# The attention of a hybrid decoder layer: the sink as a score column, the masking operation's minimum as bias, and probabilities scaled by GpSimd

## The chip, the core and the metric

The kernel runs on one core of one Trainium2 chip. Its work is spread over TensorE (PE in the profile; PEld are its weight loads), VectorE (DVE), ScalarE (ACT), GpSimd (POOL) and SyncE (SP), which run side by side and meet only at semaphores. The metric is the time of one execution on the device, in microseconds.

## The reference

One decoder layer on 1024 tokens of width 1024. What matters here is its attention: 16 query heads and 2 key heads of width 64, in blocks of 128 queries, each of which sees its own block of keys and the one before, with a causal window of 128. Every head has a learned sink, a score that takes part in the softmax and is then dropped. Beside it stands a causal pooling of a 512 wide branch.

```python
scores = einsum('bnqhgd,bnkhd->bnhgqk', qb, kb) * HEAD_DIM ** -0.5
scores = where(valid, scores, NEG_INF)
probs  = softmax(concatenate([scores, sink], axis=-1), axis=-1)[..., :-1]
out    = einsum('bnhgqk,bnkhd->bnqhgd', probs, vb)

for g, w in enumerate((2, 4, 8, 16)):        # pooling, four groups of 128 channels
    outs.append((causal sum of the last w rows of u) / count - u)
```

After it come gates, an output projection, a router and 32 experts of which each token takes 4.

## The kernel before

The function mixer computes everything up to the router in two halves (hf) of 512 tokens. In each half TensorE projects the input, queries and keys are rotated, and then comes the attention, written as a software pipeline over 32 units (UNITS). A unit is one block of 128 queries and one pair of heads. Every engine has its own loop over n, in program order, and hands on by semaphores:

- TensorE, lines 649 to 682: in step n the scores of unit n (L656), the four 128x128 transposes of the probabilities of unit n-3 (L667), and the product with the values of unit n-4 (L679). The scores of unit n wait until unit n-2 has been masked, since there are two pairs of score banks. The transposes wait for `scaled`, the product for `pt_evac`.
- VectorE, lines 951 to 978: for unit n, one operation per head that adds the mask to the scores and leaves their maximum (L960), the maximum against the sink (L964) and its negative as bias (L965). For unit n-1 the denominator (L970), its reciprocal (L971) and the product of the 128x512 probabilities with it (L973). For unit n-4 the copy of the attention output out of PSUM (L978).
- ScalarE, lines 513 to 532: for unit n two exponentials of 128x256 with their row sums (L520) and two of one column for the sinks (L525). For unit n-3 the copy of the transposed probabilities out of PSUM (L532).
- GpSimd, lines 788 to 799: the pooling of the branch, a chain of 22 operations (MIX_POOL_STEPS) that each wait for the one before: 10 shifted additions (L793), 4 divisions by the window (L795), 4 corrections of the first 16 columns (L796), 4 subtractions (L798). A small copy (L799) ends it and sets `hist_done`. It depends on nothing in the attention and nothing in the attention depends on it.

Behind the attention, TensorE multiplies the pooled branch (L685) as soon as `hist_done` stands and the last product has been issued, and then computes gates and branches (L585 to L587).

In the trace the name rows stands for scores, probabilities and transposed probabilities alike, since all three are views of that tile, and gate for the pooling's work space win. st.link waits for the operation it is given before the engine's next one.

## Time and profile before

| | us |
|---|---|
| median of three runs | 2366.23 (2365.34 to 2367.62) |
| the profiled execution | 2366.32 |
| its span | 2364.7 |
| TensorE busy | 2160.7 (91%) |
| VectorE busy | 1576.7 (67%) |
| ScalarE busy | 1256.6 (53%) |
| GpSimd busy | 542.5 (23%) |

The profiled execution took 2366.32 us, 1.6 us more than its span, and lies 0.1 us from the median. Busy shares are means over the whole span. About 1700 us of it are the experts, in which TensorE is busy nearly throughout; the attention fills some 86 us in each half, from about 130 and 542 us on, and there the granted clock of TensorE and the busy engine are others than the mean tells.

### The profile page before, as it was taken

The page shows a single profiled execution, that of the slowest core. Times are in us where ns is not written, and L with a number is a line of the kernel's source. Part 1 is how long each engine was busy: PE and PEld are TensorE (multiplying, and loading weights), DVE is VectorE, ACT ScalarE, POOL GpSimd, SP SyncE. Part 2 cuts the span into 40 slices and gives each one's busy share as a digit, 9 for nine tenths or more (in the row PEclk, how much of TensorE's full clock was granted, in tenths as well). Part 3 has the DMA queues.
Part 4 walks back from the last instruction along what each step waited for, and adds up shares of the span by engine and source line. Part 5 has one row for each costly group of instructions (what it writes and reads, how often), then busy time and mean ns, then how long its engine had stood idle before and what let it go on. Part 6 is the DMA issues. An engine that isn't in the chain of part 4 may idle for free. (4 is left out here: it accounts for less than half of the span.)

```text
span 2364.7 us, 34822 instructions
## 1 busy us (share of the span) xinstructions
PE 2160.7 (91%) x12285; PEld 1643.1 (69%) x12286; DVE 1576.7 (67%) x1799; ACT 1256.6 (53%) x1477; POOL 542.5 (23%) x522
## 2 busy tenths in 40 slices
PE   5978999797899974999999999999999999999993
PEld 4745888574588833777777777777777777777762
DVE  4487334558733354788767687768788987888872
ACT  3257223425722213677655565556667765667753
POOL 1040000034000032233322232323232332333321
PEclk8989999997999966999999999999999999999996
DMA  7210332621033225999887898889999998999965
GB/s 235 84 32 1 94 108 71 214 81 32 1 96 110 95 98 192 354 373 368 305 281 268 295 317 291 274 296 321 319 345 367 369 327 305 316 325 342 366 226 173
DMA packets 224996, 536.03 MB, mean 227 GB/s; under 512 B 27289, under 2 KB 104378, under 8 KB 224874
## 3 DMA queue, kind: packets, MB, share of 16 engines
q1 hardware_dynamic: 199722, 482.42, 57.1%
q0 software_dynamic: 24784, 52.25, 8.7%
q8 instruction: 36, 0.59, 0.1%
q10 hardware_dynamic: 432, 0.59, 0.1%
q14 instruction: 22, 0.18, 0.0%
HBM read 496.29 MB, written 38.92 MB: 226 GB/s over the span
## 5 line engine op out<-in xcount | busy, mean ns | idle before, releaser
L1294 DVE TENSOR_TENSOR w_lo_e<-raw_e,w_hi_e 128x2048 fp32r<-128x2048 f32 x384 | 872.8, 2290 | 250.3 <-ACT w_hi_e L1163 250.3
L1163 ACT ACTIVATE w_hi_e<-raw_e 128x2048 fp32r<-128x2048 f32 x384 | 727.6, 1911 | 101.4 <-PE banks L1414 98.1
L1409 PE MATMUL banks<-w_hi_e,x_hi 128*128 128x512 f32 x1024 | 335.2, 409 | 21.2 <-issue 18.9
L1409 PE MATMUL banks<-w_hi_e,x_lo 128*128 128x512 f32 x1024 | 322.6, 396 | 0.0
L1414 PE MATMUL banks<-w_lo_e,x_hi 128*128 128x512 f32 x1024 | 280.5, 396 | 0.8 <-DVE w_lo_e L1294 0.8
L448 DVE TENSOR_TENSOR w_lo_m<-raw_m,w_hi_m 128x2048 fp32r<-128x2048 f32 (+2 forms) x56 | 118.2, 2110 | 207.6 <-ACT w_hi_m L443 207.2
L1409 PEld LDWEIGHTS banks<-w_hi_e,x_hi 128*128 128x128 f32 x1024 | 183.4, 190 | 72.9 <-issue 31.1
L1414 PEld LDWEIGHTS banks<-w_lo_e,x_hi 128*128 128x128 f32 x1024 | 192.9, 189 | 47.4 <-DVE w_lo_e L1294 3.0
L1409 PEld LDWEIGHTS banks<-w_hi_e,x_lo 128*128 128x128 f32 x1024 | 194.1, 190 | 45.4
L585 PE MATMUL banks<-h_hi,w_hi_m 128*128 128x512 f32 x496 | 203.6, 410 | 17.3 <-DMA bias_rows<-in_pool_scale 13.2
L587 PE MATMUL banks<-h_hi,w_lo_m 128*128 128x512 f32 x496 | 194.5, 392 | 0.0
L586 PE MATMUL banks<-h_lo,w_hi_m 128*128 128x512 f32 x496 | 194.2, 392 | 0.0
L1409 PE MATMUL banks<-w_hi_e,a_hi 128*128 128x512 f32 x512 | 170.1, 413 | 1.6 <-ACT y L1196 1.6
L443 ACT ACTIVATE w_hi_m<-raw_m 128x2048 fp32r<-128x2048 f32 (+2 forms) x56 | 98.6, 1761 | 129.0 <-PE banks L587 118.2
L1409 PE MATMUL banks<-w_hi_e,a_lo 128*128 128x512 f32 x512 | 161.7, 397 | 0.0
L1581 POOL DMA_INDIRECT x_rows<-y_s,entries x32 | 88.8, 2774 | 294.1 <-DMA x_rows<-y,entries 294.1
L1414 PE MATMUL banks<-w_lo_e,a_hi 128*128 128x512 f32 x512 | 140.7, 396 | 0.0
L1167 ACT ACTIVATE x_hi<-banks 128x512 fp32r<-128x512 f32 x66 | 39.5, 599 | 165.1 <-PE banks L1392 165.1
L585 PEld LDWEIGHTS banks<-h_hi,w_hi_m 128*128 128x128 f32 x496 | 93.8, 189 | 43.0 <-DMA bias_rows<-in_pool_scale 13.4
L1409 PEld LDWEIGHTS banks<-w_hi_e,a_lo 128*128 128x128 f32 x512 | 97.0, 190 | 22.9
L1414 PEld LDWEIGHTS banks<-w_lo_e,a_hi 128*128 128x128 f32 x512 | 96.9, 189 | 23.0
L586 PEld LDWEIGHTS banks<-h_lo,w_hi_m 128*128 128x128 f32 x496 | 93.9, 189 | 23.7 <-issue 4.8
(264 smaller groups left out, 3203.6 us busy)
## 6 DMA issues: line engine op xcount, KB each, us to landing
raw_e<-in_w_up SPq DMA_DIRECT2D x256, 1024.0 KB, 11.0
raw_e<-in_w_down SPq DMA_DIRECT2D x128, 1024.0 KB, 11.9
raw_m<-in_w_in SPq DMA_DIRECT2D x34, 512.0 KB, 5.2
raw_m<-in_w_in SPq DMA_DIRECT2D x12, 1024.0 KB, 6.4
xs<-in_x SPq DMA_DIRECT2D x16, 512.0 KB, 6.1
raw_m<-in_w_attn_br SPq DMA_DIRECT2D x16, 512.0 KB, 4.1
raw_m<-in_w_out SPq DMA_DIRECT2D x8, 1024.0 KB, 5.0
raw_m<-in_w_pool_br SPq DMA_DIRECT2D x16, 256.0 KB, 4.4
```

What stands on the lines that cost most here:

```text
L443: nc.scalar.activation(w_hi[:, s % SPLIT, 0:n], raw[:, s % RAW, 0:n], ACT.Copy).then_inc(hi_done, 1)
L448: nc.vector.tensor_tensor(w_lo[:, s % SPLIT, 0:n], raw[:, s % RAW, 0:n], w_hi[:, s % SPLIT, 0:n].bitcast(F32), ALU.subtract).then_inc(lo_d ...
L585: nc.tensor.matmul(to, whi, mhi, start=first and i == 0, stop=False)
L586: nc.tensor.matmul(to, whi, mlo, start=False, stop=False)
L587: ins = nc.tensor.matmul(to, wlo, mhi, start=False, stop=last and i == n - 1)
L1163: nc.scalar.activation(w_hi[:, h, :], raw[:, r, :], ACT.Copy).then_inc(hi_done, 1)
L1167: nc.scalar.activation(x_hi[:, 4 * b:4 * b + 4, :].rearrange("p k n -> p (k n)"), ps[:, T_BANK, :], ACT.Copy).then_inc(xhi_done, 1)
L1294: nc.vector.tensor_tensor(w_lo[:, h, :], raw[:, r, :], w_hi[:, h, :].bitcast(F32), ALU.subtract).then_inc(lo_done, 1)
L1409: nc.tensor.matmul(ps[:, bank + c, :], m[:, 2 * s + i, :], whi[:, i, 512 * c:512 * c + 512], start=s == 0 and i == 0 and which == 0, stop= ...
L1414: ins = nc.tensor.matmul(ps[:, bank + c, :], m_hi[:, 2 * s + i, :], wlo[:, i, 512 * c:512 * c + 512], start=False, stop=s == PH_SLOTS - 1 ...
L1581: pool.indirect_dma_start(x2_quads, bass.IndirectOffsetOnAxis(ap=entries[:, 0, 3:4].bitcast(U32), axis=0), y_s[:], None, compute_op=ALU.ad ...
```

## The change

The row that the exponential reads is now 257 columns wide (WIDE): 256 scores and the sink as a last column. The masking operation works with the negated scale and a minimum in place of a maximum, and starts its minimum from the negated sink, so that what it accumulates is already the bias of the exponential; the maximum against the sink and the negation go. The exponential runs over 257 columns with scale -1, its row sum is the whole denominator, and the two exponentials of the sinks and the addition of the denominator go. A new ScalarE operation, put_sinks, copies two negated sinks into the last columns of the score tile, behind the copy of the transposed probabilities. VectorE only inverts the sum, and signals `inverted`. The product of the probabilities with the inverse moves to GpSimd, whose loop now runs over the 32 units: wait for `inverted`, multiply, then one step of the pooling chain, while there are any. The pooling therefore starts behind the first product, and `hist_done` is set behind the last.

```diff
@@ ScalarE
+            def put_sinks(n):
+                if n >= 2:
+                    act.wait_ge(exp_done, hf * UNITS + n - 1)
+                head = 2 * (n % (HEADS // 2))
+                nc.scalar.activation(scores[n % 2][:, :, 2 * P], neg_sinks[:, head:head + 2], ACT.Copy).then_inc(sink_put, 1)
+            put_sinks(0)
+            put_sinks(1)
             for n in range(UNITS + 3):
                 if n < UNITS:
                     act.wait_ge(max_done, hf * UNITS + n + 1)
+                    act.wait_ge(sink_put, hf * UNITS + n + 1)
                     if n >= 4:
                         act.wait_ge(pt_ready, hf * UNITS + n - 3)
                     for hh in range(2):
-                        nc.scalar.activation(probs[:, n % 4, 256 * hh:256 * hh + 256], scores[:, b, 256 * hh:256 * hh + 256],
-                                             ACT.Exp, bias=negmax[:, b, hh:hh + 1], scale=HD ** -0.5,
-                                             accum_out=psum_row[:, b, hh:hh + 1])
-                    for hh in range(2):
-                        head = 2 * (n % (HEADS // 2)) + hh
-                        ins = nc.scalar.activation(sexp[:, b, hh:hh + 1], sinks[:, head:head + 1], ACT.Exp, bias=negmax[:, b, hh:hh + 1])
+                        ins = nc.scalar.activation(probs[:, n % 4, hh, :], scores[b][:, hh, :], ACT.Exp, bias=negmax[:, b, hh:hh + 1],
+                                                   scale=-1.0, accum_out=psum_row[:, b, hh:hh + 1])
                     ins.then_inc(exp_done, 1)
...
+                if 1 <= n < UNITS - 1:
+                    put_sinks(n + 1)
@@ GpSimd
+            steps = pooling()
+            for m in range(UNITS):
+                pair = probs[:, m % 4, :, 0:2 * P]
+                pool.wait_ge(inverted, hf * UNITS + m + 1)
+                nc.gpsimd.tensor_tensor(pair, pair, rden[:, m % 2, :].unsqueeze(2).to_broadcast([P, 2, 2 * P]), ALU.mult).then_inc(scaled, 1)
+                next(steps, None)
@@ VectorE
                     for hh in range(2):
-                        at = slice(256 * hh, 256 * hh + 256)
-                        ins = nc.vector.tensor_tensor_reduce(out=scores[:, b, at], in0=ps[:, (4, 0)[b] + hh, 0:256], in1=mask, scale=1.0,
-                                                             scalar=-3e38, op0=ALU.add, op1=ALU.max, accum_out=smax[:, b, hh:hh + 1])
-                    st.link(ins)
-                    snk = sinks8[:, 2 * p:2 * p + 2]
-                    st.link(nc.vector.tensor_tensor(smax[:, b, :], smax[:, b, :], snk, ALU.max))
-                    nc.vector.tensor_scalar(negmax[:, b, :], smax[:, b, :], -(HD ** -0.5), None, ALU.mult).then_inc(max_done, 1)
+                        ins = nc.vector.tensor_tensor_reduce(out=scores[b][:, hh, 0:2 * P], in0=ps[:, (4, 0)[b] + hh, 0:256], in1=mask,
+                                                             scale=-(HD ** -0.5), scalar=neg_sinks[:, 2 * p + hh:2 * p + hh + 1],
+                                                             op0=ALU.add, op1=ALU.min, accum_out=negmax[:, b, hh:hh + 1])
+                    ins.then_inc(max_done, 1)
                 if 1 <= n <= UNITS:
...
                     dve.wait_ge(exp_done, hf * UNITS + m + 1)
-                    st.link(nc.vector.tensor_tensor(den[:, b, :], psum_row[:, b, :], sexp[:, b, :], ALU.add))
-                    st.link(nc.vector.reciprocal(rden[:, b, :], den[:, b, :]))
-                    pair = probs[:, m % 4, :].rearrange("p (h n) -> p h n", h=2)
-                    nc.vector.tensor_tensor(pair, pair, rden[:, b, :].unsqueeze(2).to_broadcast([P, 2, 2 * P]), ALU.mult).then_inc(scaled, 1)
+                    if m >= 2:
+                        dve.wait_ge(scaled, hf * UNITS + m - 1)
+                    nc.vector.reciprocal(rden[:, b, :], psum_row[:, b, :]).then_inc(inverted, 1)
```

Two places of the program show what moved. First GpSimd, at the start of the attention of the first half. Before:

```order
L793 TENSOR_TENSOR gate<-u 128x527 [waits merged_done,rope_done,proj_evac]
L795 TENSOR_SCALAR pooled<-gate 128x512 [waits pstep]
L796 TENSOR_TENSOR pooled<-pooled,fix 128x16 [waits pstep]
L798 TENSOR_TENSOR pooled<-pooled,u 128x512 [waits pstep]
L793 TENSOR_TENSOR gate<-u 128x527 [waits pstep]
```

And after the change:

```order
L817 TENSOR_TENSOR rows<-rows,rden 128x2x256 [waits merged_done,inverted,rope_done,proj_evac]
L806 TENSOR_TENSOR gate<-u 128x527
L817 TENSOR_TENSOR rows<-rows,rden 128x2x256 [waits inverted,pstep]
L808 TENSOR_SCALAR pooled<-gate 128x512
L817 TENSOR_TENSOR rows<-rows,rden 128x2x256 [waits inverted,pstep]
L809 TENSOR_TENSOR pooled<-pooled,fix 128x16
L817 TENSOR_TENSOR rows<-rows,rden 128x2x256 [waits inverted,pstep]
L811 TENSOR_TENSOR pooled<-pooled,u 128x512
```

The 22 pooling operations now stand behind one product of the attention each, and the first of them behind the first inverse. Second, VectorE in a unit of the middle of the attention (ISA is the masking operation and, with 128x1, the reading of its accumulator). Before:

```order
L960 ISA rows,smax<-banks,masks 128x256 [waits exp_done,scored]
L960 ISA smax 128x1
L960 ISA rows,smax<-banks,masks 128x256
L960 ISA smax 128x1
L964 TENSOR_TENSOR smax<-smax,sinks 128x2 [waits vstep]
L965 TENSOR_SCALAR negmax<-smax 128x2 [waits vstep]
L970 TENSOR_TENSOR den<-prob_sum,sexp 128x2 [waits exp_done]
L971 RECIPROCAL rden<-den 128x2 [waits vstep]
L973 TENSOR_TENSOR rows<-rows,rden 128x512 [waits vstep]
L978 COPY q<-banks 128x128 [waits pv_ready]
```

And after the change:

```order
L980 ISA odd_scores,negmax<-banks,masks,neg_sinks 128x256 [waits exp_done,scored]
L980 ISA negmax 128x1
L980 ISA odd_scores,negmax<-banks,masks,neg_sinks 128x256
L980 ISA negmax 128x1
L990 RECIPROCAL rden<-prob_sum 128x2 [waits scaled,exp_done]
L995 COPY q<-banks 128x128 [waits pv_ready]
```

Four operations have left VectorE's unit. The inverse has a new wait, on `scaled`: the product of two units earlier must have read its inverse, since there are two buffers of it. On ScalarE the unit changes from two exponentials, two sink exponentials and one copy to two exponentials, one copy and one copy of two sinks.

## Rows read from the trace of the kernel before

**Rows 1.** The page's busy times: engine, us, share, instructions

```profile
PE 2160.7 (91%) x12285; PEld 1643.1 (69%) x12286; DVE 1576.7 (67%) x1799; ACT 1256.6 (53%) x1477; POOL 542.5 (23%) x522
```

**Rows 2.** Waits in 152 to 208 us: total us, times, longest

```profile
ACT rows L520 <- DVE negmax L965: 9.5, 25, 1.5
```

**Rows 3.** Stretch, us, busy PE, PEld, DVE, ACT, POOL; clock, DMA share, GB/s

```profile
142.00:149.80 7.80, 6.66 (x32) 3.89 (x32) 7.53 (x20) 2.44 (x10) 7.24 (x8) 0.50 0.01 2
152.00:156.00 4.00, 2.46 (x22) 1.40 (x20) 3.76 (x16) 2.83 (x10) 0.79 (x2) 1.00 0.00 0
156.00:211.00 55.00, 45.25 (x386) 27.55 (x384) 51.58 (x242) 47.01 (x172) 0.00 (x0) 1.00 0.01 1
```

**Rows 4.** One unit in order of time: start us, duration us, engine

```profile
166.50 0.51 ACT L520 ACTIVATE rows<-rows,negmax 128x256 f32<-128x256 f32 x1 [0.34 <-DVE negmax L965]
...
166.80 0.70 PE L656 MATMUL banks<-k,q 64*128 64x256 f32 x4
...
167.43 0.66 PE L667 MATMUL banks<-ident,rows 128*128 128x128 f32 x4
167.49 0.47 ACT L525 ACTIVATE sexp<-sinks,negmax 128x1 f32<-128x1 f32 x2
167.57 0.41 DVE L960 CUSTOM_DVE_ANT_0 rows<-banks,masks 128x256 f32<-128x256 f32 x1
167.86 0.57 ACT L532 ACTIVATE rows<-banks 128x512 f32<-128x512 f32 x1
...
168.37 0.16 DVE L964 TENSOR_TENSOR smax<-smax,sinks 128x2 f32<-128x2 f32 x1
...
168.49 0.67 PE L679 MATMUL banks<-rows,v 128*64 128x128 f32 x8 [0.40 <-ACT rows L532]
...
168.77 0.51 ACT L520 ACTIVATE rows<-rows,negmax 128x256 f32<-128x256 f32 x1 [0.33 <-DVE negmax L965]
...
169.03 0.69 DVE L973 TENSOR_TENSOR rows<-rows,rden 128x512 f32<-128x512 f32 x1
...
169.64 0.28 DVE L978 COPY q<-banks 128x128 f32<-128x128 f32 x1
```

**Rows 5.** GpSimd's pooling beside VectorE, in order of time

```profile
126.90 1.06 POOL L793 TENSOR_TENSOR gate<-u 128x527 f32<-128x527 f32 x1 [93.90 <-ACT u L507]
...
142.96 1.27 POOL L798 TENSOR_TENSOR pooled<-pooled,u 128x512 f32<-128x512 f32 x1
142.96 1.27 DVE L964 TENSOR_TENSOR smax<-smax,sinks 128x2 f32<-128x2 f32 x1
...
152.60 0.25 POOL L799 COPY u<-u 128x64 f32<-128x64 f32 x1
```

**Rows 6.** GpSimd's pooling operations by form: busy us, mean ns

```profile
L795 POOL TENSOR_SCALAR pooled<-gate 128x512 f32<-128x512 f32 x8 | 11.9, 1492 | 0.7
...
L798 POOL TENSOR_TENSOR pooled<-pooled,u 128x512 f32<-128x512 f32 x8 | 10.2, 1272 | 0.6
```

**Rows 7.** The reciprocal's line: ns least, median, most

```profile
L971 DVE RECIPROCAL rden<-den x64: 166/166/168, 134.0 to 624.7; 128x2 f32<-128x2 f32 x64
```

**Rows 8.** TensorE at its lower clock, in order of time

```profile
142.12 1.13 PE L679 MATMUL banks<-rows,v 128*64 128x128 f32 x8 [2.00 <-ACT rows L532]
...
143.17 1.23 PE L656 MATMUL banks<-k,q 64*128 64x256 f32 x4
...
144.33 1.11 PE L667 MATMUL banks<-ident,rows 128*128 128x128 f32 x4
```

**Rows 9.** First masking and last output copy of both halves

```profile
130.22 0.41 DVE L960 CUSTOM_DVE_ANT_0 rows<-banks,masks 128x256 f32<-128x256 f32 x1
...
215.57 0.29 DVE L978 COPY q<-banks 128x128 f32<-128x128 f32 x1 [0.47 <-PE banks L679]
...
542.54 0.41 DVE L960 CUSTOM_DVE_ANT_0 rows<-banks,masks 128x256 f32<-128x256 f32 x1
...
628.82 0.29 DVE L978 COPY q<-banks 128x128 f32<-128x128 f32 x1 [0.47 <-PE banks L679]
```

More of the change, by code:

```diff
@@ L214, in mixer @@
     bv_row, br_row = sb("bv_row", [P, P]), sb("br_row", [P, E])
-    sinks, sinks8 = sb("sinks", [P, HEADS]), sb("sinks8", [P, HEADS])
+    neg_sinks = sb("neg_sinks", [P, HEADS])
     bias_rows, bias = sb("bias_rows", [NB, P]), sb("bias", [P, NB])
@@ L243, in mixer @@
     merged = flat.rearrange("p (m n) -> p m n", n=HALF)
-    scores = flat[:, 0:1024].rearrange("p (b n) -> p b n", b=2)
-    probs = flat[:, 1024:3072].rearrange("p (b n) -> p b n", b=4)
+    WIDE = 2 * P + 1
+    odd_scores = sb("odd_scores", [P, 2, WIDE])
+    scores = [flat[:, 0:2 * WIDE].rearrange("p (h n) -> p h n", h=2), odd_scores[:]]
+    probs = flat[:, 2 * WIDE:10 * WIDE].rearrange("p (b h n) -> p b h n", b=4, h=2)
     probs_t = flat[:, 3072:4096].rearrange("p (b n) -> p b n", b=2)
@@ L293, in mixer @@
     rope_ready, rope_done = sem("rope_ready"), sem("rope_done")
-    scored, max_done, exp_done = sem("scored"), sem("max_done"), sem("exp_done")
-    scaled, pt_ready, pt_evac = sem("scaled"), sem("pt_ready"), sem("pt_evac")
+    scored, max_done, exp_done, sink_put = sem("scored"), sem("max_done"), sem("exp_done"), sem("sink_put")
+    scaled, inverted, pt_ready, pt_evac = sem("scaled"), sem("inverted"), sem("pt_ready"), sem("pt_evac")
     pv_ready, o_evac = sem("pv_ready"), sem("o_evac")
@@ L363, in load_constants @@
                   (bv_row[:], b_in[0:1, O_V:O_U].to_broadcast([P, P])), (br_row[:], b_router[0:1, :].to_broadcast([P, E])),
-                  (sinks[:], attn_sinks[0:1, :].to_broadcast([P, HEADS])),
+                  (neg_sinks[:], attn_sinks[0:1, :].to_broadcast([P, HEADS])),
                   (pool_mix[:], pool_w.rearrange("g c d -> c g d")),
@@ L787, in _, with pooling @@
             pool.wait_ge(merged_done, hf * KT)
-            for g, w in enumerate(POOL_WINDOWS):
-                src, n = u[:, g, :], 1
-                i = 0
-                while n < w:
-                    lo = 2 * n - 1
-                    st.link(nc.gpsimd.tensor_tensor(win[i % 2][:, lo:], src[:, lo:], src[:, lo - n:HIST + HALF - n], ALU.add))
-                    src, n, i = win[i % 2], 2 * n, i + 1
-                st.link(nc.gpsimd.tensor_scalar(pooled[:, g, :], src[:, HIST:], 1.0 / w, None, ALU.mult))
-                st.link(nc.gpsimd.tensor_tensor(pooled[:, g, 0:HIST], pooled[:, g, 0:HIST],
-                                                fix[:, bass.ds(hf, 1), HIST * g:HIST * g + HIST].rearrange("p a n -> p (a n)"), ALU.mult))
-                st.link(nc.gpsimd.tensor_tensor(pooled[:, g, :], pooled[:, g, :], u[:, g, HIST:], ALU.subtract))
+            def pooling():
+                for g, w in enumerate(POOL_WINDOWS):
+                    src, n = u[:, g, :], 1
+                    i = 0
+                    while n < w:
+                        lo = 2 * n - 1
+                        yield st.link(nc.gpsimd.tensor_tensor(win[i % 2][:, lo:], src[:, lo:], src[:, lo - n:HIST + HALF - n], ALU.add))
+                        src, n, i = win[i % 2], 2 * n, i + 1
+                    yield st.link(nc.gpsimd.tensor_scalar(pooled[:, g, :], src[:, HIST:], 1.0 / w, None, ALU.mult))
+                    yield st.link(nc.gpsimd.tensor_tensor(pooled[:, g, 0:HIST], pooled[:, g, 0:HIST],
+                                                          fix[:, bass.ds(hf, 1), HIST * g:HIST * g + HIST].rearrange("p a n -> p (a n)"), ALU.mult))
+                    yield st.link(nc.gpsimd.tensor_tensor(pooled[:, g, :], pooled[:, g, :], u[:, g, HIST:], ALU.subtract))
+            steps = pooling()
[4 more added lines that the diff above has]
+                next(steps, None)
+            assert next(steps, None) is None
             nc.gpsimd.tensor_copy(u[:, :, 0:HIST], u[:, :, HALF:HALF + HIST]).then_inc(hist_done, 1)
@@ L925, in _ @@
                 nc.vector.tensor_copy(bias[:], ps[:, 2, 0:NB])
-                nc.vector.tensor_scalar(sinks8[:], sinks[:], float(HD) ** 0.5, None, ALU.mult).then_inc(bias_done, 1)
+                nc.vector.tensor_scalar(neg_sinks[:], neg_sinks[:], -1.0, None, ALU.mult).then_inc(bias_done, 1)
                 dve.wait_ge(bias_done, 1)
```

6 lines of the change are left out of this document (3 added, 3 removed).

## The prediction

> **What bounds the kernel now.** The page's busy times come first: TensorE is busy for 91% of the span, VectorE for 67%, GpSimd for 23% [rows 1]. That is a mean over stages. The change touches only the attention of each half, so I read that stage by itself, with the busy times by stretch. From 156 to 211 us VectorE is busy 51.58 of 55.00 us, TensorE 45.25 and ScalarE 47.01, with nothing on GpSimd [rows 3]. The timeline of one unit shows what the remaining VectorE time is: the gaps between its instructions, not waits [rows 4]. VectorE starts the masking at 167.57 and reaches the maximum against the sink at 168.37 (0.80 us), the product with the inverse at 169.03 (0.66 us for the four small operations), the output copy at 169.64 (0.61 us) and is through with it 0.20 us later: 2.27 us, which is also ScalarE's distance from one unit to the next, 166.50 to 168.77. ScalarE waits 0.33 us in every unit for the bias, 25 times in this stretch [rows 2, 4]. So VectorE bounds the attention, at 2.27 us a unit.
>
> Before 152 us it is slower, and the rows tell why. GpSimd's pooling runs there, from 126.90 to 152.60 [rows 5]. A maximum of 128x2, 0.16 us when alone [rows 4], takes 1.27 us when it starts with a GpSimd subtraction of 1.27 us [rows 5]: the small VectorE operation ends when GpSimd's does. TensorE meanwhile runs at a granted clock of 0.50, its lower level of 1.2 GHz, although it is busy 6.66 of 7.80 us [rows 3]. The attention of the first half lasts from 130.22 to 215.86, 85.6 us; that of the second from 542.54 to 629.11, 86.6 us [rows 9]; 32 units at 2.27 would be 72.8, so 13 us of it are the slow units beside the pooling and the emptying of the pipeline.
>
> **VectorE's part.** Per unit the sum of the denominator, the maximum, the negation and the product go; masking 0.80, reciprocal 0.20 and copy 0.20 stay: 1.2 us instead of 2.27. Masking now takes its start value from a column and scales: the trace has no such form, so it costs between nothing and one more small operation's 0.2 us; at 1.4 us VectorE still has slack, and I take nothing. Nor does VectorE meet GpSimd any more: the reciprocal took 166 to 168 ns in all 64 cases, those beside the pooling among them [rows 7], and masking reads one operand from PSUM. The Trainium skill, "SBUF — State Buffer", section "Who interferes with whom", has the rule behind this: VectorE and GpSimd share one pair of ports, and a VectorE operation with two SBUF inputs and a GpSimd operation that reads SBUF lock each other out for a whole instruction. By that rule, too, nothing that is left on VectorE is held up, and the trace agrees as far as it shows the same forms.
>
> **ScalarE's part.** The two sink exponentials (0.37 us from 167.49 to 167.86 [rows 4]) go, and one copy of two columns comes. Its nearest row is one sink exponential, 0.28 us; since the next exponential waits for its end I add 0.05 for the signal: 0.33. Bounds are 0.19 (the distance of two sink exponentials) and 0.57 (the copy of 512 columns). ScalarE's unit is then 0.99 for the exponentials, 0.57, 0.33: 1.89 us.
>
> **GpSimd's part** decides. It gets 32 products of 128x512 a half. The nearest row is the subtraction of 128x512, in place, two inputs, 1.27 us [rows 6]; a pause of 0.08 (0.6 us for 8 operations [rows 6]) lies beside each operation: 1.35. The lower bound is the addition of 527 columns, 1.06 us [rows 5]; the upper the scaling of 512 columns, 1.49 [rows 6]. I take 1.27 because operand layout and size are the same and only the operation is another. The pooling itself takes 25.7 us for its 22 steps, pauses included [rows 5], now one step behind each of the first 22 products. These units then cost 1.35 + 25.7/22 = 2.52 us on GpSimd, more than any other engine needs at full clock, and the last ten only 1.35.
>
> The Trainium skill, "GPSIMD Engine Reference", section "Engine selection", speaks against such a move: elementwise work of two inputs belongs on VectorE, GpSimd being about twice as slow. The trace agrees on the ratio (1.27 against the 0.69 us of VectorE's product [rows 4, 6]). From 4497 ns for 2048 columns (same page, section "Elementwise — side-by-side cycle accounting") an estimate for 512 is 1.12 us, which would make the sum about 7 us better over both halves; it is not used.
>
> **The sum for the first half.** Masking starts at 130.22 as now. The first inverse is ready after masking 0.80, exponentials 0.99, reciprocal 0.2 and some 0.15 of signals: the first product starts at 132.35. The 22nd product ends 22 x 1.35 + 25.7 minus the last pooling step (1.33) later, at 132.35 + 29.7 + 24.4 = 186.4. The next ends 2.7 us on. From there GpSimd is ahead, and the others set the pace. TensorE needs 0.63 for the scores (166.80 to 167.43), about 0.6 for transposes and 0.6 for the product: 1.83 [rows 4]. The ring from scores through masking, exponentials, ScalarE's copy and the product back to the scores two units later is 0.75 + 0.80 + 0.99 + 0.57 + 0.6 + 0.1 = 3.8 for two units, 1.9 a unit. With ScalarE's own 1.89 I take 1.95. The scores of the last unit are issued ahead of the transposes of unit 28, six units on: 186.4 + 2.7 + 11.7 = 200.8. Its masking, exponentials, inverse and product take 0.8 + 1.0 + 0.25 + 1.35, transposes, ScalarE's copy, values and the output copy another 2.4, signals included: end at 206.6 or so. Against 215.86 that is 9.2 us less.
>
> The second half has the same 25.7 us of pooling and the same units; with 76.4 us instead of 86.6 it gives 10.2. The sum is 19.4.
>
> **TensorE's clock** takes something back. At the lower level the product, scores and transposes follow each other after 1.05 and 1.16 us and the transposes need 1.06 or so: 3.27 us a unit [rows 8], more than GpSimd's 2.52. At the start of each half TensorE waits for the first units and will be at this level, as now. But then it, and not GpSimd, is the bound: it works without a gap from the second transposes on, some 6 us after the first masking, while now it has gaps of 2 us for ScalarE [rows 8]. So I expect the clock back sooner than now. GpSimd, whose steps differ in length, has about 3 us of slack through the four buffers of probabilities. I charge 1 us a half, with bounds of 0 and 3.
>
> Once at full clock TensorE is busy 1.83 of 2.52 us, 73%. Now it holds 1.00 with 45.25 of 55.00 us, and from 152 to 156 with 2.46 of 4.00 [rows 3], 61%; I take it that it holds.
>
> What stood behind is untouched: the pooled branch waits for `hist_done`, now set after the 32nd product and its 0.25 us copy, while TensorE, ScalarE and VectorE still need 2.4 us for that unit. If GpSimd were late there, each us would count. Weights for the gates are loaded and split already. 19.4 - 2 = 17.4 us off the profiled execution's 2366.3, which equals the median: **2349 us**.
>
> **The rivals.** (a) The product is as cheap as the addition, 1.06: 22 x 0.21 = 4.6 us less a half, 2340 us. For it: the addition has two inputs as well. Against: the subtraction of the same size never does it. Chance 0.13.
>
> (b) The clock falls back between GpSimd's products. Where TensorE is at the lower level a unit costs 3.27 and not 2.52; half of the 22 units so would cost 8 us a half, and leaves 2350 + 14 = 2363, within 0.2%. For it: 27% of idle time in every unit, and the clock that stayed at 0.50 from 142 to 149.8 us although TensorE was busy 85% of that stretch [rows 3]. Against: the 61% that held. The same time comes out of a product of 1.6 us. Chance 0.17, of which 0.09 within 0.2%.
>
> (c) The slower end: GpSimd's product is dear. It has a broadcast operand and rows of 257 apart, a form that no row shows. Each 0.1 us costs 2.2 us a half, so at 1.27 + 8.7/22 = 1.67 us the gain is gone. At 2.0 us GpSimd bounds all 32 units: 132.35 + 32 x 2.08 + 25.7 = 224.6, plus 2.4 us of tail is 227.0, 11 us later than now, 2388 us in all. For it: scaling of one input already takes 1.49, so a multiplication may be slower than a subtraction. Against: 512 elements at 1.67 would be a third more than any row. Chance 0.14.
>
> (d) The change does not remove VectorE's load: it does, four operations a unit are gone from its program, so this only survives as masking becoming dearer, which up to 1 us a unit stays hidden under GpSimd's 2.52.
>
> **How the numbers follow.** My forecast, 2341 to 2358, has 0.56: its lower end is the product near 1.1, its upper the product at 1.49 (22 x 0.22 = 4.8 a half, 2359). With (a) 0.13, (b) 0.17 and (c) 0.14 that makes 1. About 0.2%, 4.7 us, is what a measurement of this kernel tells from no change. Faster by more is 0.56 + 0.13 + 0.08 = 0.77, within it 0.09, slower 0.14. The range goes from 2338, which takes in most of (a), to 2366, which takes in (b), and leaves (c) out.
>
> **What would show it.** In the changed kernel's profile: GpSimd's product line near 1270 ns with 64 instances; a distance of about 2.5 us between them for 22 units and 1.9 to 2.0 for ten; VectorE idle for about half of the attention, and no small operation of it above 0.2 us; ScalarE's copy of the sinks near 280 ns; a granted clock of 1.00 from some 12 us after the first masking; attention stretches of 77 us. Wrong would make it: a product above 1.67 us, a clock of 0.50 deep into the stretch, or GpSimd waiting long for `inverted`.

## The result and the profile after

The changed kernel takes 2330.2 us (median of four runs, 2329.4 to 2331.3) against 2366.1 for the kernel before beside it: a ratio of 0.985, with an interval of 0.983 to 0.987. Forecast were 2349 us and a range of 2338 to 2366. The direction was right; the gain is 36 us and not 17, and the time lies below the range.

The page's busy times, to be held against [rows 1]:

```profile
span 2327.8 us, 34680 instructions
PE 2151.9 (92%) x12285; PEld 1638.9 (70%) x12286; DVE 1501.1 (64%) x1543; ACT 1239.5 (53%) x1413; POOL 606.7 (26%) x586
```

VectorE gave up 75.6 us of work and 256 instructions, four a unit; GpSimd took on 64.2 us and 64 instructions. The span is 36.9 us shorter (2364.7 before).

Busy time by stretch (us of the stretch; busy PE, PEld, DVE, ACT, POOL; granted clock, DMA share, GB/s), to be held against [rows 3]:

```profile
130.00:138.00 8.00, 6.72 (x30) 4.05 (x32) 4.92 (x25) 6.42 (x25) 5.57 (x5) 0.50 0.34 98
138.00:142.00 4.00, 4.00 (x32) 2.43 (x30) 2.22 (x12) 1.95 (x8) 3.84 (x6) 0.79 0.02 4
142.00:158.00 16.00, 15.20 (x136) 9.34 (x134) 10.28 (x52) 13.68 (x49) 15.37 (x16) 1.00 0.01 2
156.00:200.00 44.00, 39.79 (x339) 24.52 (x338) 24.95 (x117) 33.62 (x117) 32.45 (x33) 1.00 0.01 1
```

VectorE was busy 94% of its stretch before and is now busy 57% of it (24.95 of 44). From 142 to 158 GpSimd is the full engine, 15.37 of 16 us. TensorE's clock is at its higher level from 142 us, where before it stood at 0.50 until 149.8.

The timeline (start, duration, engine), with the first masking and the last output copy of each half, which answer to [rows 9], one unit of VectorE, which answers to [rows 4], and GpSimd at the start and around the end of the pooling:

```profile
129.87 0.48 DVE L980 CUSTOM_DVE_ANT_0 rows<-banks,masks,neg_sinks 128x256 f32<-128x256 f32 x1
...
132.27 1.04 POOL L817 TENSOR_TENSOR rows<-rows,rden 128x512 f32<-128x512 f32 x1 [100.30 <-DVE rden L990]
133.27 1.06 POOL L806 TENSOR_TENSOR gate<-u 128x527 f32<-128x527 f32 x1
134.41 1.04 POOL L817 TENSOR_TENSOR rows<-rows,rden 128x512 f32<-128x512 f32 x1
...
152.85 0.48 DVE L980 CUSTOM_DVE_ANT_0 rows<-banks,masks,neg_sinks 128x256 f32<-128x256 f32 x1 [0.33 <-PE banks L666]
153.18 0.19 ACT L520 ACTIVATE rows<-neg_sinks 128x2 f32<-128x2 f32 x1
...
153.66 0.16 DVE L990 RECIPROCAL rden<-prob_sum 128x2 f32<-128x2 f32 x1
...
154.05 0.29 DVE L995 COPY q<-banks 128x128 f32<-128x128 f32 x1 [0.23 <-PE banks L689]
...
176.53 1.04 POOL L817 TENSOR_TENSOR rows<-rows,rden 128x512 f32<-128x512 f32 x1
177.52 1.28 POOL L811 TENSOR_TENSOR pooled<-pooled,u 128x512 f32<-128x512 f32 x1
178.88 2.04 POOL L817 TENSOR_TENSOR rows<-rows,rden 128x512 f32<-128x512 f32 x2
...
183.22 1.04 POOL L817 TENSOR_TENSOR rows<-rows,rden 128x512 f32<-128x512 f32 x1 [1.05 <-DVE rden L990]
...
187.12 1.04 POOL L817 TENSOR_TENSOR rows<-rows,rden 128x512 f32<-128x512 f32 x1 [1.05 <-DVE rden L990]
...
198.19 0.29 DVE L995 COPY q<-banks 128x128 f32<-128x128 f32 x1 [0.47 <-PE banks L689]
...
525.15 0.48 DVE L980 CUSTOM_DVE_ANT_0 rows<-banks,masks,neg_sinks 128x256 f32<-128x256 f32 x1
...
593.42 0.29 DVE L995 COPY q<-banks 128x128 f32<-128x128 f32 x1 [0.46 <-PE banks L689]
```

The attention now lasts 68.6 us in either half, against 85.6 and 86.6: 17.0 and 18.0 us less. That is 35.0 of the 36.9 us. The rest lies outside the attention: the first masking starts 0.35 us earlier and what follows the second attention is 1.5 us shorter. The changed kernel profiled a second time needed 2.8 us more behind its second attention, with the same 68.6 us in either half, so these 1.5 us can't be put down to the change. Twenty-two pairs of a product and a pooling step go from 132.27 to 178.88 without a wait, 2.12 us a unit. Behind them GpSimd waits for the inverse, and two units take 187.12 - 183.22 = 3.90, 1.95 each. VectorE, which never waited in [rows 4], waits here for the scores (0.33) and for the product of the values (0.23).

The lines of the two operations of the change and of the reciprocal (ns least, median, most):

```profile
L817 POOL TENSOR_TENSOR rows<-rows,rden x64: 1033/1038/1042, 132.3 to 589.3; 128x512 f32<-128x512 f32 x64
L520 ACT ACTIVATE rows<-neg_sinks x32: 188/192/196, 128.1 to 585.5; 128x2 f32<-128x2 f32 x32
L990 DVE RECIPROCAL rden<-prob_sum x64: 158/161/166, 131.9 to 589.1; 128x2 f32<-128x2 f32 x64
```

The product's 1.04 us is below the 1.27 of the subtraction of its size [rows 6] and below the addition of [rows 5]. The next operation starts 1.00 us after it (132.27 to 133.27), so there is no pause to add. Only behind a pooling step does GpSimd pause, 0.08 us (133.27 + 1.06 to 134.41), since the product there waits for that step.

### The profile page after: what moved, and what is told of

Same layout as the page of the kernel before. It is cut to its first block and busy times, and to the rows that moved or that the text cites. A ratio compares the mean times of both kernels' runs of the same rounds, so it can differ in the third digit from the quotient of the medians.

```text
span 2327.8 us, 34680 instructions
## 1 busy us (share of the span) xinstructions
PE 2151.9 (92%) x12285; PEld 1638.9 (70%) x12286; DVE 1501.1 (64%) x1543; ACT 1239.5 (53%) x1413; POOL 606.7 (26%) x586
## 5 line engine op out<-in xcount | busy, mean ns | idle before, releaser
L1180 ACT ACTIVATE w_hi_e<-raw_e 128x2048 fp32r<-128x2048 f32 x384 | 727.6, 1910 | 98.4 <-PE banks L1431 98.2
L1426 PE MATMUL banks<-w_hi_e,x_hi 128*128 128x512 f32 x1024 | 334.9, 408 | 21.2 <-issue 18.9
L1590 POOL DMA_INDIRECT x_rows<-y,entries x32 | 87.5, 2735 | 88.6 <-ACT y_s L1216 83.8
```

Source lines behind the costliest of these rows:

```text
L1180: nc.scalar.activation(w_hi[:, h, :], raw[:, r, :], ACT.Copy).then_inc(hi_done, 1)
L1426: nc.tensor.matmul(ps[:, bank + c, :], m[:, 2 * s + i, :], whi[:, i, 512 * c:512 * c + 512], start=s == 0 and i == 0 and which == 0, stop= ...
L1590: pool.indirect_dma_start(x2_dram, bass.IndirectOffsetOnAxis(ap=entries[:, 0, 1:2].bitcast(U32), axis=0), y[:], None, compute_op=ALU.add). ...
```

## The experiments

Two questions stood: why is the product cheap, and does it explain the gain, or is the gain the shorter work of VectorE? The attention's length is read as above, from the first masking to the end of the last output copy; the pace is that of the later units. The kernels were timed in four groups, each with the kernel before beside it, which took 2363.0 to 2366.3 us; rows of different groups compare by their ratios.

| kernel | us | ratio to before (interval) | attention, us | us a unit |
|---|---|---|---|---|
| before | 2363 to 2366 | 1 | 85.6, 86.6 | 2.27 |
| move alone | 2361.3 | 0.999 (0.998 to 1.000) | 84.2, 83.9 | 2.5, then 2.28 |
| bias alone | 2349.1 | 0.993 (0.991 to 0.994) | 76.8, 76.8 | 2.13 |
| form alone | 2332.0 | 0.987 (0.985 to 0.989) | 69.3, 69.0 | 1.95 |
| changed | 2330.2 | 0.985 (0.983 to 0.987) | 68.6, 68.6 | 2.12, then 1.95 |
| changed, again | 2329.8 | 0.985 (0.984 to 0.987) | 68.6, 68.6 | 2.12, then 1.95 |
| pooling first | 2364.8 | 0.999 (0.999 to 1.000) | 85.0, 85.3 | 1.95 |
| before, without pooling | 2386.5 | 1.009 (1.007 to 1.010) | 78.8, 78.3 | 2.27 |
| product twice | 2388.6 | 1.011 (1.009 to 1.012) | 98.4, 97.2 | 3.2, then about 2 |
| operations by themselves | 2337.4, one run | | 68.6, 68.6 | |
| four forms by turns | 2391.6, one run | | 99.0, 99.9 | |
| spread | 2325.5 | 0.984 (0.983 to 0.985) | 66.4, 65.8 | 1.95 |
| form, later | 2322.1 | 0.982 (0.980 to 0.983) | 65.1, 65.1 | 1.81 |
| spread, later | 2318.7 | 0.981 (0.980 to 0.982) | 62.5, 62.0 | 1.81 |

**Operations of GpSimd by themselves.** 41 of them ahead of the pooling of the first half:

```diff
+a, b, pa = g2_row[:, 0:512], g2_row[:, 512:1024], pooled[:, 0, :]
+few = g2_row[:, 0:2].unsqueeze(2).to_broadcast([P, 2, 2 * P])
+    pr.link(nc.gpsimd.tensor_tensor(pa, a, b, ALU.mult))
...
+    pr.link(nc.gpsimd.tensor_tensor(h2x(pa), h2x(a), few, ALU.mult))
```

> The changed kernel with 41 extra GpSimd operations on 128x512 early in the first half, where GpSimd has nothing to do before the attention; each waits for the one before. Forms: product, subtraction and addition of two different streams into a third place; product and subtraction with a broadcast operand; subtraction and product in place; scaling of one stream. Theory 1 (the operation decides): both subtractions of two full streams near 1.27 us, every product and addition near 1.04, broadcast or not. Theory 2 (in place or not decides): in place 1.27 whatever the operation, else 1.04. Theory 3 (the broadcast saves a stream): products of two full streams 1.27, with a broadcast operand 1.04. Scaling stays at 1.49. The kernel's time should stay at 2330 since this lies ahead of the attention (pooling may start late by nothing).

Lines 803, 805 and 807 are product, subtraction and addition of two full rows; 811 and 813 subtraction and product of two full rows, in place; 809 is the product with two columns broadcast (the subtraction so, line 815, has the same least of 1040); 817 is the scaling (ns least, median, most):

```profile
L803 POOL TENSOR_TENSOR pooled<-g_row x5: 1351/1617/1621, 34.7 to 40.9; 128x512 f32<-128x512 f32 x5
...
L805 POOL TENSOR_TENSOR pooled<-g_row x5: 1324/1341/1591, 42.6 to 48.5; 128x512 f32<-128x512 f32 x5
...
L807 POOL TENSOR_TENSOR pooled<-g_row x5: 1262/1277/1625, 49.9 to 55.7; 128x512 f32<-128x512 f32 x5
...
L809 POOL TENSOR_TENSOR pooled<-g_row x5: 1040/1367/2972, 57.4 to 64.4; 128x512 f32<-128x512 f32 x5
...
L811 POOL TENSOR_TENSOR pooled<-pooled,g_row x5: 1283/1296/1300, 67.5 to 73.0; 128x512 f32<-128x512 f32 x5
...
L813 POOL TENSOR_TENSOR pooled<-pooled,g_row x5: 1620/1623/3227, 74.3 to 82.8; 128x512 f32<-128x512 f32 x5
...
L817 POOL TENSOR_SCALAR pooled<-g_row x5: 1488/1492/1814, 92.6 to 99.3; 128x512 f32<-128x512 f32 x5
```

The stretch also has work of VectorE beside it, so the least of each line is compared. With a broadcast operand product and subtraction both take 1.04, not in place; "in place or not" (theory 2) falls with that, as the kernel's own product is in place and takes the same. With two full rows the least are 1.26 to 1.35, and 1.62 for the product in place: every one is dearer than the broadcast forms, and the product, by its medians of 1.62, is the dearest of them. So with a broadcast operand the arithmetic does not matter here, while with two full rows it may.

The kernel itself was 7 us slower than expected, in its one run. VectorE's first scalings of 128x512, 0.43 us each in the changed kernel, take 1.38 to 1.40 beside these operations, and the first attention starts at 137.20 and not at 129.87; its length is unchanged.

**The same in the kernel's own place.** A second operation of no effect in every unit, in four forms by turns:

```diff
+form = m % 4
+if form == 0:
+    again.link(nc.gpsimd.tensor_tensor(pair, pair, one, ALU.mult))
+elif form == 1:
+    again.link(nc.gpsimd.tensor_tensor(pair, pair, zero, ALU.subtract))
...
+else:
+    again.link(nc.gpsimd.tensor_tensor(pair.rearrange("p h (c n) -> p h c n", c=2), pair.rearrange("p h (c n) -> p h c n", c=2), ones[:].unsqueeze(1).unsqueeze(1).to_broadcast([P, 2, 2, P]), ALU.mult))
```

> The changed kernel with a second, idle operation on GpSimd in every unit, of the product's size and place, in four forms by turns: product by one through a broadcast of two columns, subtraction of zero through the same broadcast, addition of zero through it, and product by ones read as a full stream. Theory 'stream' (a broadcast operand costs no second read, so the operation takes what a broadcast one takes whatever the arithmetic): 1.00 to 1.05 us for the three broadcast forms, 1.3 to 1.6 us for the streamed one. Theory 'arithmetic' (a product is cheap, a subtraction dear, as the 1.00 of the changed kernel's product and the 1.27 of the pooling's subtraction would say): 1.0 for both products, 1.27 for the subtraction and about 1.1 for the addition. The time is about 60 us above the changed kernel's by both.

Groups of GpSimd by form, 130 to 220 us (busy us, mean ns | idle):

```profile
L831 POOL TENSOR_TENSOR rows<-rows,rden 128x512 f32<-128x512 f32 x29 | 30.1, 1038 | 2.3
L830 POOL TENSOR_TENSOR rows<-rows,ones 128x512 f32<-128x512 f32 x7 | 8.9, 1271 | 0.4
L824 POOL TENSOR_TENSOR rows<-rows,ones 128x512 f32<-128x512 f32 x8 | 8.3, 1039 | 99.5 <-DVE rden L1004 99.1
L826 POOL TENSOR_TENSOR rows<-rows,nought 128x512 f32<-128x512 f32 x8 | 8.3, 1038 | 0.5
L828 POOL TENSOR_TENSOR rows<-rows,nought 128x512 f32<-128x512 f32 x7 | 7.3, 1039 | 0.5
...
L809 POOL TENSOR_TENSOR gate<-u 128x527 f32<-128x527 f32 x4 | 4.3, 1064 | 0.0
...
L809 POOL TENSOR_TENSOR gate<-gate 128x513 f32<-128x513 f32 x1 | 1.3, 1273 | 0.0
```

Product, subtraction and addition with a broadcast operand: 1.04, three times. The product by a streamed row, 128 ones read four times over: 1.27, the subtraction's price of [rows 6]. "Arithmetic" falls: in the same place the same product costs 0.23 us less when its second operand is a broadcast of two columns.

That a second full operand always costs more does not follow. The last two lines are pooling additions of one tile with itself, shifted by 1 and by 8 columns: two full operands each, and 1.06 and 1.27. What decides between 1.06, 1.27 and 1.62 for two full operands stays open.

**The product twice.**

```diff
+again.link(nc.gpsimd.tensor_tensor(pair, pair, ones[:, 0:2].unsqueeze(2).to_broadcast([P, 2, 2 * P]), ALU.mult))
 nc.gpsimd.tensor_tensor(pair, pair, rden[:, m % 2, :].unsqueeze(2).to_broadcast([P, 2, 2 * P]), ALU.mult).then_inc(scaled, 1)
```

> The changed kernel with a second, equal GpSimd product per unit (by ones, in place, with a wait for it), so the result stays. If GpSimd's queue is what paces the first 22 units (2.12 us each): 22 x 1.08 = 24 us more a half and up to 0.2 us on each of the last ten, 2378 to 2384 in all. If TensorE's and ScalarE's ring at 1.95 us were the pace and GpSimd had slack, the increase would be under 10 us a half, below 2350. TensorE is then busy 57% of a unit; if its clock falls to the lower level it needs 3.27 us a unit, which is about GpSimd's own 3.2, so the time hardly tells, but the granted clock does.

It came to 2388.6, 58 us above the changed kernel and a little above the range. The first 22 units take 71.1 us and not 46.6, 3.23 each: the 24.5 us a half of the expectation, so GpSimd's queue paces them. What is above the range comes behind them: from the 23rd unit's first product to the end of the attention the first half takes 24.8 us, the changed kernel 19.6. There the granted clock is low again, as the windows show:

```profile
150.00:160.00 10.00, 5.65 (x48) 3.43 (x48) 3.98 (x19) 5.90 (x21) 9.52 (x10) 1.00 0.00 1
160.00:170.00 10.00, 7.63 (x48) 4.75 (x48) 3.84 (x18) 5.12 (x18) 9.53 (x10) 0.72 0.01 2
170.00:200.00 30.00, 19.19 (x148) 11.47 (x144) 12.82 (x58) 16.27 (x57) 28.50 (x28) 0.92 0.00 1
200.00:216.00 16.00, 14.94 (x94) 9.27 (x96) 6.66 (x32) 8.46 (x31) 14.19 (x16) 0.68 0.01 1
```

GpSimd is busy 95% of the time until 200 us, and TensorE, busy 5.65 of 10 us, is granted 0.72 behind it and 0.68 later. That is rival (b), at a unit of 3.2 us; in the changed kernel, whose TensorE is busy 15.20 of 16 us beside the pooling, the clock stays at 1.00.

**The form alone.** Sink column and minimum as bias; the product stays on VectorE, the pooling in front:

```diff
+nc.vector.tensor_tensor(pair, pair, rden[:, b, :].unsqueeze(2).to_broadcast([P, 2, 2 * P]), ALU.mult).then_inc(scaled, 1)
-nc.gpsimd.tensor_tensor(pair, pair, rden[:, m % 2, :].unsqueeze(2).to_broadcast([P, 2, 2 * P]), ALU.mult).then_inc(scaled, 1)
```

> The sink column and the minimum as bias, but the product stays on VectorE and the pooling runs ahead on GpSimd as in the kernel before. VectorE's unit is then 0.81 + 0.2 + 0.61 + 0.2 = 1.8 us. Theory A (both parts are needed: the small operations are half of it, the product and its lockout with the pooling the rest): about 2.0 us a unit from 152 us on, but the first ones still slow beside the pooling, 9 to 10 us less a half, about 2347. Theory B (the small operations were all that counted): 2330 to 2334. Theory C (VectorE's product is what counted): above 2358.

It came to 2332.0 without a single product on GpSimd. Its ratio of 0.987 and the changed kernel's 0.985 have intervals that overlap; by the attention it is 0.7 and 0.4 us a half behind. That is theory B's time: the product did not have to leave VectorE for the gain. VectorE's product line (ns), and the stretch 162 to 190:

```profile
L985 DVE TENSOR_TENSOR rows<-rows,rden x64: 691/694/1697, 132.1 to 591.4; 128x512 f32<-128x512 f32 x64
...
162.00:190.00 28.00, 26.55 (x234) 16.49 (x235) 26.14 (x102) 23.91 (x87) 0.00 (x0) 1.00 0.01 2
```

The unit is 1.95 here too. VectorE's work of 0.80 + 0.2 + 0.61 + 0.2 = 1.81 fits into it (busy 26.14 of 28 us), and beside the pooling it has one operation that GpSimd holds up (most: 1.70 us) and not four.

**The move alone.** The old maximum, negation, sink exponentials and sum; only the product goes to GpSimd, between the pooling steps:

```diff
-nc.vector.tensor_tensor(pair, pair, rden[:, b, :].unsqueeze(2).to_broadcast([P, 2, 2 * P]), ALU.mult).then_inc(scaled, 1)
+nc.gpsimd.tensor_tensor(pair, pair, rden[:, m % 2, :].unsqueeze(2).to_broadcast([P, 2, 2 * P]), ALU.mult).then_inc(scaled, 1)
```

> The product moves to GpSimd between the pooling steps, but the softmax keeps its maximum against the sink, its negation and its denominator on VectorE and the sink exponentials on ScalarE. VectorE's work is 2.27 - 0.61 = 1.66 us a unit. Theory A (the port lockout): three small operations a unit use what GpSimd holds nearly all the time now, each waits up to 1 us, a unit takes 2.6 us or more, and the kernel is no faster than before, 2360 to 2385. Theory B (only the sum of VectorE's busy time counts): GpSimd paces as in the changed kernel, 2330 to 2340.

No gain. One unit in order of time shows the first part of why:

```profile
159.98 0.16 DVE L975 TENSOR_TENSOR smax<-smax,sinks 128x2 f32<-128x2 f32 x1
160.08 1.06 POOL L796 TENSOR_TENSOR gate<-gate 128x525 f32<-128x525 f32 x1
160.18 0.99 DVE L976 TENSOR_SCALAR negmax<-smax 128x2 f32<-128x2 f32 x1
...
161.21 0.51 ACT L521 ACTIVATE rows<-rows,negmax 128x256 f32<-128x256 f32 x1 [0.94 <-DVE negmax L976]
```

The negation of 128x2, 0.17 us by itself, ends when GpSimd's addition does, and ScalarE stands 0.94 us for it. So the two engines meet not only at semaphores. Over the first half the maxima and negations take 22.4 us where the kernel before had 15.3, now that GpSimd's work is spread along the attention:

```profile
L975 DVE TENSOR_TENSOR smax<-smax,sinks 128x2 f32<-128x2 f32 x32 | 12.5, 389 | 1.1
...
L976 DVE TENSOR_SCALAR negmax<-smax 128x2 f32<-128x2 f32 x32 | 9.9, 311 | 1.1
```

The Trainium skill, "SBUF — State Buffer", section "Who interferes with whom", counts a `tensor_scalar` among the operations that can take both ports and so be blocked for a whole instruction; the trace agrees, with 0.99 us for the negation.

The second part shows once the pooling has ended. From 192 to 208 us the small operations are at their own 0.15 to 0.17 us, and no engine is full:

```profile
192.00:208.00 16.00, 13.50 (x116) 8.34 (x116) 11.27 (x64) 12.91 (x49) 6.74 (x8) 1.00 0.01 2
...
194.19 1.04 POOL L807 TENSOR_TENSOR rows<-rows,rden 128x512 f32<-128x512 f32 x1 [1.85 <-DVE rden L984]
...
203.30 1.04 POOL L807 TENSOR_TENSOR rows<-rows,rden 128x512 f32<-128x512 f32 x1 [1.68 <-DVE rden L984]
```

Four units take 203.30 - 194.19 = 9.11, 2.28 each, although VectorE is busy for 70% only. So in the old form something else than VectorE's load holds a unit at 2.28. The prediction's own ring (scores, masking, exponentials, ScalarE's copy, values, back to the scores two units later) gives it: with the maximum and negation, 0.33 us, and the sink exponentials, 0.37, its 3.8 becomes 4.5 for two units, 2.25 a unit. This is an estimate from the rows of the kernel before.

**The bias alone.** The kernel before, with the masking's minimum as bias; sink exponentials, sum and product as they were:

```diff
+    scale=-(HD ** -0.5), scalar=sinks8[:, 2 * p + hh:2 * p + hh + 1],
+    op0=ALU.add, op1=ALU.min, accum_out=negmax[:, b, hh:hh + 1])
-st.link(nc.vector.tensor_tensor(smax[:, b, :], smax[:, b, :], snk, ALU.max))
-nc.vector.tensor_scalar(negmax[:, b, :], smax[:, b, :], -(HD ** -0.5), None, ALU.mult).then_inc(max_done, 1)
```

> The kernel before with one part of the change: the masking operation starts from the negated sink, scales, and takes the minimum, so that its result is the bias; the maximum against the sink and the negation go. The sink exponentials, the sum of the denominator and VectorE's product stay, the pooling stays ahead on GpSimd. Theory A (VectorE's load sets the unit): two of four small operations go, 0.33 of 2.27 us, 1.94 a unit, 21 us over 64 units, and two of three operations that GpSimd could hold go too: 2336 to 2345. Theory B (it is the chain from masking through the bias to ScalarE, not the load): ScalarE needs 0.99 + 0.37 + 0.57 = 1.93 and a ring through its copy 0.05 to 0.1 more, so about 2.0: 2335 to 2340, and the first ten units without stalls. Theory C (the sum of the denominator is still held behind every pooling step and the product with it): first units unchanged, 2345 to 2352.

2349.1 lies in C's range, but not for C's reason: the first eight units take 19.7 us and not 26.0, so most of the stalls are gone. The pace is what missed, 2.13 and not 1.94. From 170 to 200 us:

```profile
170.00:200.00 30.00, 26.45 (x225) 16.07 (x226) 27.85 (x114) 27.30 (x100) 0.00 (x0) 1.00 0.01 2
```

VectorE and ScalarE are both busy for over 90%. VectorE's 0.80 + 0.2 + 0.2 + 0.61 + 0.2 = 2.0 us of work and ScalarE's 1.93 with the sink exponentials leave little slack. The ring as estimated above gives the pace: 0.33 us less for two units is 0.17 less a unit, and 2.28 - 0.17 = 2.11 against 2.13 measured. The other part of the gain (76.8 to 69.3 us) is the sink column: one sum on VectorE, and on ScalarE 0.47 us of exponentials ahead of the copy, in the ring, for 0.19 behind it.

**The kernel before without its pooling**, its rows set to zero:

```diff
-for g, w in enumerate(POOL_WINDOWS):
...
+nc.gpsimd.memset(pooled[:], 0.0)
```

> The kernel before without the pooling: the 22 steps are left out and the pooled rows set to zero, so that nothing is on GpSimd beside the attention. It prices what the pooling does to the first units of the old form. Theory A (VectorE's operations held behind GpSimd's, with ScalarE and TensorE waiting for them): the first eight units take 2.27 like the rest, 85.6 us becomes 77 to 80, 6 to 8 us less a half: 2348 to 2354. Theory B (the slow start is the lower TensorE clock, which the waits do not cause): 1 to 3 us less a half, 2357 to 2362.

The whole time, 2386.5, says nothing here: other pooled rows send tokens to other experts, and TensorE has 12909 matmuls instead of 12285. The attention can be read by itself: 78.8 and 78.3 us, 6.8 and 8.3 less than [rows 9]. That is theory A's price of the pooling's collisions in the old form.

**All pooling ahead of the products**, the rest as changed:

```diff
-steps = pooling()
+for _ in pooling():
+    pass
...
-    next(steps, None)
```

> The changed kernel with all pooling steps ahead of the first product instead of between the products. By the sum: the first product starts when the pooling ends, 25.7 us after it began, some 20 us later than now, and the 32 units then follow at 1.95: 2368 to 2376 with a restart at the lower clock. If something else than GpSimd's products set the first units (the ring, the clock), less of the 20 us a half would come out: 2345 to 2360.

2364.8, a little below the range of the sum: the whole gain is gone. The first product waits until 152.16, and then runs at the ring's 1.95:

```profile
150.82 1.26 POOL L811 TENSOR_TENSOR pooled<-pooled,u 128x512 f32<-128x512 f32 x1
152.16 3.03 POOL L818 TENSOR_TENSOR rows<-rows,rden 128x512 f32<-128x512 f32 x3
```

It costs 16.4 and 16.8 us in the two halves and not 20. The first product comes 19.3 us later behind the first masking, but without a pooling step behind each product 22 units take 1.95 and not 2.12, 3.7 us less, which the expectation's sum did not set against the delay. That makes 15.6; the rest is not isolated, but TensorE's clock stands at 0.50 once more when the products begin (150 to 156 us).

**The changed kernel again**, for the next two.

> The changed kernel itself, beside the two that follow. 2330 by every theory.

**The pooling spread over all 32 units**, three steps ahead of the first product:

```diff
+AHEAD = 3
+SPREAD = MIX_POOL_STEPS - AHEAD
...
+for _ in range(AHEAD):
+    next(steps)
...
-    next(steps, None)
+    if (m + 1) * SPREAD // UNITS > m * SPREAD // UNITS:
+        next(steps, None)
```

> The changed kernel with its 22 pooling steps spread over the attention: three ahead of the first product, the other 19 evenly over the 32 units, in place of one behind each of the first 22 products. Theory A (GpSimd, at 2.12 us a unit for the first 22 units, paces the changed kernel, and the ring through the score banks paces the rest at 1.95): a unit takes 1.95 throughout, 22 x 0.17 = 3.7 us a half less at most, 2323 to 2327. Theory B (the first 22 units are paced by the ring and the lower TensorE clock at the start as well, as the kernel with the new form alone, without GpSimd, ended its attention no earlier): 2328 to 2331, no difference.

2325.5 against 2329.8 on the same chip, with all five runs below all four, as theory A had it; its stretch stands first in the fence below.

**Spread, and the product of the values a unit later,** in TensorE's loop and in VectorE's:

```diff
-for n in range(UNITS + 4):
+for n in range(UNITS + 5):
...
-    if n >= 4:
-        m = n - 4
+    if n >= 5:
+        m = n - 5
```

> As the spread kernel, and the product with the values and the output copy come one unit later, so that TensorE no longer waits for ScalarE's copy of the same unit's transposes before it starts the product. Theory A (the ring of scores, masking, exponentials, ScalarE's copy and product of values sets 1.95): with the copy out of the ring the next limit is ScalarE's 1.87 or TensorE's 1.83, 10 units or 32 units by 0.08 to 0.1: 3 to 6 us below the spread kernel. Theory B (1.95 is ScalarE's own load with its pauses): same as the spread kernel within 2 us, the extra unit of drain even costs 0.5 us a half.

6.8 us less on the same chip, 2318.7, a little more than theory A's 3 to 6. Spread alone, from 158 to 174:

```profile
158.00:174.00 16.00, 15.18 (x133) 9.52 (x132) 10.36 (x49) 13.74 (x50) 13.05 (x14) 1.00 0.01 2
```

The same stretch with the values later:

```profile
158.00:174.00 16.00, 16.00 (x144) 10.19 (x144) 11.37 (x54) 14.72 (x55) 14.16 (x15) 1.00 0.01 2
```

TensorE has no idle time left. 1.95 was the ring through ScalarE's copy, and behind it TensorE's own 1.81 is the bound. ScalarE does its unit in less than that.

**The form alone, values later**, so without products on GpSimd:

> The kernel with the form alone (sink column and minimum as bias, product on VectorE, pooling ahead), with the product of the values and the output copy one unit later, as in the kernel that spread the pooling and did this. Theory A (VectorE, busy 26.14 of 28 us there, becomes the bound as soon as the ring is out of the way, and only with the product on GpSimd can the unit get below 1.9): 2328 to 2333, no gain over the 2332 of the form alone. Theory B (VectorE is not near its bound and the move to GpSimd is worth nothing here either): 2322 to 2327.

```profile
160.00:190.00 30.00, 29.50 (x266) 18.84 (x264) 29.41 (x117) 27.66 (x100) 0.00 (x0) 1.00 0.01 2
```

2322.1, theory B by its number. But VectorE is busy 29.41 of 30 us: it is at its bound together with TensorE, both at 1.81, and so A's reading of its load is right and its pace wrong. Against the spread kernel with the values later the ratios, 0.982 and 0.981, can't be told apart, so what the move is worth here in time stays open. In the traces the spread kernel's attention is 2.6 and 3.0 us shorter, all of it in the first twelve units (21.2 and 20.7 us against 23.7), but 2.2 us of that are lost again outside the attention, about what two profiles of one kernel differ by there.

## Why the prediction missed, point by point

**The bound before** was read rightly, but not whole. VectorE has no idle time in its unit of 2.27 us, and its stalls behind the pooling cost what was said: without pooling the old form gains 7 to 8 us a half. But the ring through VectorE, ScalarE and TensorE has the same length, 2.28 us a unit where the product alone has moved. The prediction worked the ring out for the new form only. The form shortens both bounds, the move only VectorE's load, and so the move alone gains nothing.

**The step that failed is GpSimd's product.** It was taken as 1.27 + 0.08 of pause from the in-place subtraction, with the 1.06 of the addition as lower bound. It takes 1.04, and 1.00 from start to start, below that bound. The reason given, same layout and size, was false in one point: the subtraction reads two full rows, the product one and a broadcast of two columns. The prediction named the broadcast only as something that might make the product dearer, in rival (c). That is 22 x 0.23 = 5.1 us a half. The pause was a mistake of its own: it belongs to a step that the next one waits for, the 25.7 us already held it for all 22 pooling steps, and nothing waits for the product before the next step. With the overlap of 0.04 that is 22 x 0.12 = 2.6, together 7.7 us a half.

**The pooling steps** took 24.6 us in their new place and not 25.7 (46.6 less 22 x 1.00), 1.1 us a half: where the kernel before took 0.71 us for a correction of 128x16 and 1.17 and 1.22 on average for the additions of 525 and 521 columns, all three are now at their 0.22 and 1.06.

**TensorE's clock** was charged with 1 us a half. It is back at 1.00 by 142 us, as expected, but GpSimd never waited from its first product on, so the lower clock lay wholly beside it, within the slack that the prediction named: nothing was to be charged.

**Start and end.** Against these terms the stretch behind the 22nd product is 0.8 us a half longer than the 20.2 worked out (177.52 to 198.48), and the first product comes 2.40 us behind the first masking and not 2.13, 0.3 longer. The sum for the attentions: 2 x (7.7 + 1.1 + 1.0 - 0.8 - 0.3) = 17.4, with a measured difference of 35.0 - 17.4 = 17.6. Outside them lie the other 1.9 us, which no term had and of which 1.5 are no more than two profiles of one kernel differ.

The estimate that stood beside the sum, 1.12 us from the Trainium skill, "GPSIMD Engine Reference", section "Elementwise — side-by-side cycle accounting", was nearer to the 1.04 of the trace than the row that was preferred to it.

**Right** were the first product at 132.35 (132.27, by luck: it comes 0.27 us later behind a masking that starts 0.35 earlier), the ring's 1.95 for the last ten units, masking that comes to 0.81 with its new form, the reciprocal, and VectorE idle for over 40%. ScalarE's copy of the sinks is 0.19 and not 0.28 to 0.33; with the ring above it that changed nothing.

**The rivals.** (a) was the nearest: its price for the product, 1.06, is right within 0.02, but its time is 10 us too long, as it kept the pause and the other terms. (b) does exist, but at 3.2 us a unit and not at 2.12. (c) and (d) fell.

**What the sum could not tell** is which edit earns the gain. It costed the whole only. By the ratios the form alone gives 31 us (0.987) where the whole change gives 34 to 36 (0.985), and the move alone nothing; put on top of the form, with one pooling step behind each of the first products, the move gives some 1 us by the attentions' lengths, less than the times tell apart. In the changed kernel GpSimd is the bound for 22 of 32 units, and with all the pooling ahead of the products the whole gain is gone. Spreading the steps takes GpSimd out again, and moving the values by a unit opens the ring: 2318.7 us, ratio 0.981, with the form alone and values later beside it at 0.982.

## What to carry to other kernels

Price an operation from a row with the same operands, not only with the same size; a broadcast operand is a different form, and where no row has it the range has to reach below the nearest row as well as above. When a change has two parts, work out each alone and name what bounds the unit before and after each: here a ring through three engines, 2.28 us in the old form and 1.95 in the new, made the relief of VectorE's load beyond that worthless. Small operations of VectorE beside a busy GpSimd can cost the length of GpSimd's operation, as the maximum and the negation here did, so removing them is worth more than their own duration.

## What was not expected of the hardware

- GpSimd's 128x512 operation in float32 took 1.04 us with a two-column broadcast as second operand, for product, subtraction and addition alike, and 1.27 for the product in the same place by a streamed one; scaling by a constant, with one input, took 1.49, more than either.
- With two full operands it varied: additions of a tile with itself, shifted by 1, 2 or 4 columns, took 1.06, shifted by 8 columns 1.27, streamed products 1.27 in one place and 1.35 to 1.62 in another; the cause is open.
- In the kernel with the product twice TensorE's granted clock fell to 0.72 and 0.68 in mid-attention, at a unit of 3.2 us; in the spread kernel, busy 15.18 of 16 us, it held 1.00.
